# Rotary turns and latent norms placed inside the projection, one preparation stage and one attention list for two kinds of attention

## The diff under test

The rotary turns of NSA's queries and keys and of MLA's shared key, the norm of the latents and the gates' sigmoid become work of the projection stage: after job `n` an engine may get a piece of `Rotation`. The order of the projection's chunks is turned, so that keys, values, gates and latents (columns 1024 to 1719) come first and queries and compressed keys last. All that is left of NSA's and MLA's preparation is one stage, `prepare_stage`, with a fixed order of work on each engine; the shared MLA key is transposed once and copied eight times where it was transposed eight times. Both attentions are one list of 48 steps in one stage. The diff, cut to its core:

```diff
-IN2 = [(0, 512), (512, 1024), (1024, 1536), (1536, 1720)]
+IN2 = [(1024, 1536), (1536, 1720), (0, 512), (512, 1024)]
...
+        aside = beside and beside(ctx, evac_done)
+        if aside:
+            block.gpsimd(aside.gpsimd)
...
+                if aside:
+                    (aside.scalar if e == "act" else aside.vector)(eng, n)
...
-def rope_stage(k, name, spans, cos, sin):
...
+class Rotation:
...
+    def sync(self, sp):
...
+    def gpsimd(self, pool):
...
+    def scalar(self, act, n):
...
+        nc = self.k.nc
+        if n == 6:
+            act.wait_ge(self.evac_done["act"], 4)
+            act.wait_ge(self.evac_done["dve"], 4)
+            for i, v in enumerate(self.latents()):
+                for t in range(NT):
+                    nc.scalar.activation(self.o[:, 0, t * P:t * P + v.shape[2] // 2].bitcast(BF16), v[:, t, :], ACT.Square,
+                                         accum_out=self.ss[:, i, t:t + 1]).then_inc(self.summed, 1)
+                    act.wait_ge(self.summed, i * NT + t + 1)
+            for i, v in enumerate(self.latents()):
+                nc.scalar.activation(self.rms[:, i, :], self.ss[:, i, :], ACT.Sqrt, bias=self.k.eps[:], scale=1.0 / v.shape[2]).then_inc(self.rooted, 1)
+        if n == 14:
+            nc.scalar.activation(self.gates[:].rearrange("p t h n -> p t (h n)"), self.tok[:, :, GA:GA + 24], ACT.Sigmoid)
+    def turn(self, dve, v, r, cos, sin, dst=None):
...
+            dve.wait_ge(self.added, self.rounds)
+        ops.tensor_tensor(r[..., 0:half], v[..., half:], sin[..., 0:half].to_broadcast(shape[:-1] + [half]), ALU.mult).then_inc(self.turned, 1)
+        ops.tensor_tensor(r[..., half:], v[..., 0:half], sin[..., half:].to_broadcast(shape[:-1] + [half]), ALU.mult).then_inc(self.turned, 1)
+        dve.wait_ge(self.turned, 3 * self.rounds + 2)
+        ops.tensor_tensor(v, v, cos.to_broadcast(shape), ALU.mult).then_inc(self.turned, 1)
+        self.rounds += 1
+        dve.wait_ge(self.turned, 3 * self.rounds)
+        if dst is None:
+            ops.tensor_tensor(v, v, r, ALU.add).then_inc(self.added, 1)
+        else:
+            ops.tensor_tensor(dst, v.rearrange("p (g r) w -> p r g w", g=G2), r.rearrange("p (g r) w -> p r g w", g=G2), ALU.add).then_inc(self.added, 1)
+    def vector(self, dve, n):
...
+        if n == 9:
+            dve.wait_ge(self.rooted, 2)
+            nc.vector.reciprocal(self.inv[:], self.rms[:]).then_inc(self.inverted, 1)
+            dve.wait_ge(self.inverted, 1)
+            for i, v in enumerate(self.latents()):
+                nc.vector.tensor_tensor(v, v, self.inv[:, i].unsqueeze(2).to_broadcast(list(v.shape)), ALU.mult)
+            kr = self.tok[:, :, KR:KR + DR]
+            self.turn(dve, kr, self.r[:, 0:NT * DR].rearrange("p (t w) -> p t w", w=DR), k.cos_b[:], k.sin_b[:])
+        if n == 11:
+            dve.wait_ge(self.kw_added, 1)
+            dve.wait_ge(self.evac_done["act"], 6)
+            dve.wait_ge(self.evac_done["dve"], 6)
+            for t in range(NT):
+                q = self.tok[:, t, 0:H2 * DK2].rearrange("p (n w) -> p n w", w=DK2)
+                self.turn(dve, q, self.r[:].rearrange("p (n w) -> p n w", w=DK2), k.cos_a[:, t].unsqueeze(1), k.sin_a[:, t].unsqueeze(1),
+                          self.o[:, t, :].rearrange("p (r g w) -> p r g w", r=R2, w=DK2))
+        if n in (13, 15):
+            dve.wait_ge(self.evac_done["act"], (n + 1) // 2)
+            dve.wait_ge(self.evac_done["dve"], (n + 1) // 2)
+            for t in (n - 13, n - 12):
+                kk = self.tok[:, t, KC:KC + 512].rearrange("p (c x) -> p c x", c=2)[:, :, 0:P].rearrange("p c (n w) -> p c n w", w=DK2)
+                self.turn(dve, kk, self.r[:, 0:256].rearrange("p (c n w) -> p c n w", c=2, w=DK2), k.cos_a[:, t].unsqueeze(1).unsqueeze(1),
+                          k.sin_a[:, t].unsqueeze(1).unsqueeze(1))
...
-def compress_stage(k, l, tok, kcmp, vbd):
+def prepare_stage(k, l, tok, o, gates, pos, qT, ksT, mqT, mkT, mv):
...
+        ups = [("q", *j) for j in UPQ] + [("v", t) for t in range(NT)] + [("k", h) for h in range(H2)]
...
+            def up(n):
...
+            for i, c0 in enumerate((CQ, CQ + P, CKV)):
+                turn(bank[i], columns_of(tok, c0, P)).then_inc(lat_turned, 1)
+            for r in range(R2):
+                turn(bank[4 + r], columns_of(o, r * P, P)).then_inc(q_turned, 1)
+            turn(bank[3], columns_of(tok, KW, P)).then_inc(ks_turned, 1)
+            pe.wait_ge(lat_act, 1)
+            turn(bank[0], columns_of(tok, VC, P)).then_inc(kc_turned, 1)
+            pe.wait_ge(lat_dve, 1)
+            turn(bank[1], columns_of(tok, KC, P)).then_inc(kc_turned, 1)
+            pe.wait_ge(lat_act, 2)
+            turn(bank[2], columns_of(tok, KS, P)).then_inc(ks_turned, 1)
+            wait_chunk(k, pe, ("up", l))
+            up(0)
+            up(1)
+            pe.wait_ge(ks_taken, 1)
+            turn(bank[3], columns_of(tok, KR - DN, DQ)).then_inc(kr_turned, 1)
+            for n in range(2, 8):
+                up(n)
             pe.wait_ge(zeroed, 3)
             pe.wait_ge(placed, 4)
             for kv in "kv":
                 wait_chunk(k, pe, ("cmp", l, kv))
             for u in range(CB // 2):
                 for i in range(2):
...
+                    mm = nc.tensor.matmul(bank[0][64 * i:64 * i + 64, 0:CHID], x[i][:, u, :], w1[i][:, u, :], start=(u == 0), stop=(u == CB // 2 - 1))
+            for n in range(8, 12):
+                up(n)
             pe.wait_ge(activated, 1)
             for m in range(2):
+                tr = nc.tensor.transpose(bank[1][:, m * P:(m + 1) * P], hid[:, m * P:(m + 1) * P], k.ident[:])
             tr.then_inc(hid_turned, 1)
+            for n in range(12, 15):
+                up(n)
+            pe.wait_ge(small_loaded, 16 * 3)
...
+            for n in range(15, 20):
+                up(n)
+            pe.wait_ge(kcmp_made, G2)
+            pe.wait_ge(vbd_made, R2)
+            for t in range(NT):
+                for r in range(R2):
+                    for g, sc in enumerate((bank[2], bank[0])):
...
+            mm.then_inc(k.groups_done, 1)
+            pe.wait_ge(rot_added, 1)
+            for h in range(H2):
+                if h < 4:
+                    pe.wait_ge((up_act, up_dve)[h % 2], 9 + h // 2)
+                else:
+                    pe.wait_ge(mq_taken, h - 3)
+                turn(bank[4 + h % 4], columns_of(tok, h * DQ, DQ)).then_inc(mq_turned, 1)
+            pe.wait_ge(kr_spread, H2)
+            pe.wait_ge(vbd_made, 2 * R2)
+            for g, out in enumerate((bank[3], bank[1])):
+                pe.wait_ge(weighed, g + 1)
+                for t in range(NT):
+                    tr = nc.tensor.transpose(out[:, t * P:(t + 1) * P], s[g][:, t].rearrange("p r n -> p (r n)"), k.ident[:])
+                tr.then_inc(ca_turned, 1)
+            pe.wait_ge(mq_taken, H2)
+            for g in range(G2):
+                pe.wait_ge(ca_taken, g + 1)
+                for t in range(NT):
+                    mm = nc.tensor.matmul(ov[:, t, g * 256:(g + 1) * 256], pT[:, g, t * P:(t + 1) * P], vbd[:, g, :], start=True, stop=True)
+                mm.then_inc(valued, 1)
...
+            for i, gain in ((0, k.q_norm[:, l, 0:1]), (2, k.kv_norm[:, l, :])):
+                act.wait_ge(lat_turned, i + 1)
+                nc.scalar.activation(lat[:, i, :], bank[i], ACT.Copy, scale=gain).then_inc(lat_act, 1)
+            for r in (0, 2):
+                act.wait_ge(q_turned, r + 1)
+                nc.scalar.activation(qT[:, r, :], bank[4 + r], ACT.Copy, scale=SCALE).then_inc(q_act, 1)
+            for j, b in ((1, 3), (0, 2)):
+                act.wait_ge(ks_turned, 2 - j)
+                nc.scalar.activation(ksT[:, j, :], bank[b], ACT.Copy).then_inc(ks_taken, 1)
+            for n in (0, 2, 4, 6):
+                take_up(n)
+            act.wait_ge(kr_turned, 1)
+            for h in range(H2):
+                nc.scalar.activation(mkT[DN:DQ, h, :], bank[3][DN:DQ, :], ACT.Copy).then_inc(kr_spread, 1)
+            act.wait_ge(k.groups_done, cmp_done)
+            nc.scalar.activation(hid[:], bank[0][:, 0:CHID], ACT.Silu).then_inc(activated, 1)
+            for n in (8, 10, 12, 14):
+                take_up(n)
             act.wait_ge(made, 1)
...
+                nc.scalar.activation(kcmp[64 * g:64 * g + 64, :], bank[2][64 * g:64 * g + 64, g * CPAD:(g + 1) * CPAD], ACT.Copy).then_inc(kcmp_made, 1)
+            for n in (16, 18):
+                take_up(n)
...
+                nc.scalar.activation(s[g][:], s[g][:], ACT.Exp).then_inc(raised, 1)
+            for h in range(3):
+                take_q(h)
+            raise_scores(0)
+            for h in range(3, 6):
+                take_q(h)
+            raise_scores(1)
+            for h in range(6, 8):
+                take_q(h)
+            for g, b in enumerate((bank[3], bank[1])):
+                act.wait_ge(ca_turned, g + 1)
```

(178 more changed lines are left out.)

177 lines of the change are left out of this document (38 added, 139 removed).

## The computation

```python
for l in range(2):
    h = rms_norm(x, attn_norm[l])
    (q_a, k_c, v_c, k_s, v_s, k_w, v_w, g_a, c_q, c_kv, k_r) = split(h @ w_in[l], offsets)    # 1720 columns
    # "NSA": 8 query heads of 64 in 2 groups of keys
    q_a = rope(heads(q_a, 8), cos_a, sin_a)
    k_cmp = compress(rope(heads(k_c, 2)), cmp_pos_k[l], cmp_w1_k[l], cmp_w2_k[l])   # silu(flat @ w1) @ w2
    v_cmp = compress(heads(v_c, 2), cmp_pos_v[l], cmp_w1_v[l], cmp_w2_v[l])
    gates = sigmoid(g_a)
    o_a = gates0 * attend(q_a, k_cmp, v_cmp) + gates1 * attend(q_a, rope(k_s), v_s) + gates2 * attend(q_a, rope(k_w), v_w)
    # "MLA": 8 heads, queries and keys of 64 + 32, values of 64, from latents of 256 and 128
    q = rms_norm(c_q, q_norm[l]) @ w_q_up[l];  q[..., 64:] = rope(q[..., 64:], cos_b, sin_b)
    k_nope, v = split(rms_norm(c_kv, kv_norm[l]) @ w_kv_up[l])
    k = concat(k_nope, rope(k_r))
    o_b = causal_attention(q, k, v)
    x = x + concat(rms_norm(o_a), rms_norm(o_b)) @ w_out[l]
    x = x + square(relu(rms_norm(x, mlp_norm[l]) @ w_ff1[l])) @ w_ff2[l]
return rms_norm(x, final_norm)
```

## The kernel as it stood

| | |
|---|---|
| median of three executions | 3191.64 us |
| the profiled execution | 3195.7 us, span 3193.9 us |
| TensorE (PE) busy | 2815.0 us, 88% of the span |
| VectorE (DVE) busy | 1222.9 us, 38% |
| ScalarE (ACT) busy | 787.7 us, 25% |
| GpSimd (POOL) busy | 301.9 us, 9% |
| mean granted TensorE clock | 0.93 of full speed |

### Its profile

One profiled execution on the slowest core, in us unless ns is written; L12 is line 12 of the kernel. 1 busy time (PEld: TensorE's weight loads), 2 busy tenths in 40 slices (PEclk: granted clock), 3 DMA queues, 4 the chain that ended last, 5 costly groups with the idle time before them and its releaser, 6 DMA issues. The chain is left out here.

```text
span 3193.9 us, 55735 instructions
## 1 busy us (share of the span) xinstructions
PE 2815.0 (88%) x21332; PEld 1871.3 (59%) x21333; DVE 1222.9 (38%) x2466; ACT 787.7 (25%) x1646; POOL 301.9 (9%) x391
## 2 busy tenths in 40 slices
PE   5988675999999988999967788999999687999998
PEld 4975574333333323333346566788887565778886
DVE  2236544222222222222233564433433375544433
ACT  3225321101000000011121344422323144532322
POOL 1000000222222212222201000000000100000000
PEclk8999676999999989999988899999999788999999
DMA  6234007899999999799942200122221200022221
GB/s 190 81 115 170 1 14 286 352 409 397 406 407 408 392 411 407 283 398 408 407 136 79 62 1 27 53 103 83 106 104 56 90 18 27 1 80 106 106 79 53
DMA packets 182017, 583.85 MB, mean 183 GB/s; under 512 B 31764, under 2 KB 70868, under 8 KB 132644
## 3 DMA queue, kind: packets, MB, share of 16 engines
q1 hardware_dynamic: 160708, 557.25, 44.6%
q0 software_dynamic: 16992, 23.05, 3.3%
q10 hardware_dynamic: 4098, 0.49, 0.1%
HBM read 563.17 MB, written 17.56 MB: 182 GB/s over the span
## 5 line engine op out<-in xcount | busy, mean ns | idle before, releaser
L1880 PE MATMUL moe_up<-expert_w,mod 128*32 128x512 f32 x2040 | 245.7, 613 | 28.8 <-issue 19.5
L1880 PE MATMUL moe_up<-ring,mod 128*32 128x512 f32 x1696 | 209.6, 619 | 21.2 <-DMA ring<-in_exp_w_up 16.6
L1991 DVE TENSOR_TENSOR mod<-moe_up,mod 128x512 f32<-128x512 f32 x85 | 58.8, 692 | 440.8 <-PE moe_up L1880 439.9
L361 PE MATMUL mlp_bank<-hT_hi,mlp_w 128*128 128x512 f32 x512 | 199.4, 390 | 0.0
L362 PE MATMUL mlp_bank<-hT_lo,mlp_w 128*128 128x512 f32 x512 | 199.2, 389 | 0.0
L363 PE MATMUL mlp_bank<-hT_hi,mlp_w 128*128 128x512 f32 x512 | 199.2, 389 | 0.0
L361 PE MATMUL mlp_bank<-mlp_w,mlp_u_hi 128*128 128x512 f32 x512 | 199.2, 389 | 0.0
L362 PE MATMUL mlp_bank<-mlp_w,mlp_u_hi 128*128 128x512 f32 x512 | 199.2, 389 | 0.0
L363 PE MATMUL mlp_bank<-mlp_w,mlp_u_lo 128*128 128x512 f32 x512 | 199.2, 389 | 0.0
L403 ACT ACTIVATE mlp_w<-ring 128x1024 fp32r<-128x1024 f32 x128 | 125.1, 1052 | 207.6 <-PE mlp_bank L363 207.6
L1968 ACT ACTIVATE mod<-mod 128x256 f32<-128x256 f32 x85 | 35.4, 417 | 567.6 <-DVE mod L1993 567.6
(11 more groups left out here) (506 smaller groups left out, 5501.1 us busy)
## 6 DMA issues: line engine op xcount, KB each, us to landing
expert_w<-in_exp_w_up SPq DMA_DIRECT2D x97, 1024.0 KB
ring<-in_exp_w_up SPq DMA_DIRECT2D x75, 1024.0 KB
ring<-in_w_ff SPq DMA_DIRECT2D x32, 2048.0 KB, 8.9
expert_w<-in_exp_w_down SPq DMA_DIRECT2D x47, 1024.0 KB
ring<-in_exp_w_down SPq DMA_DIRECT2D x39, 1024.0 KB
moe_w<-in_exp_w_up SPq DMA_DIRECT2D x37, 1024.0 KB
ring<-in_ada_w SPq DMA_DIRECT2D x12, 2048.0 KB, 11.5
hT<-in_exp_w_up SPq DMA_DIRECT2D x24, 1024.0 KB
```

Of the source, the lines that this page charges most:

```text
L361: nc.tensor.matmul(out, lhsT.hi, rhs.hi, start=(i == 0), stop=False)
L1880: mm = nc.tensor.matmul(up[quarter[q], :], rowsT[:, c % 2, quarter[c // 2]], w[:, q], start=(c == 0), stop=(c == UPS - 1))
L1991: nc.vector.tensor_tensor(pre, up[:], bias_up, ALU.add).then_inc(up_taken, 1)
```

## Expected

TensorE was taken to bound projection, attentions and MLP, but not the two preparations. Per layer 4 + 60 + 8 = 72 us would replace 122.7, about 100 us in all: 3192 - 100 = 3092 us, range 3065 to 3122.

## Measured

Faster: a run takes 3.7% less time than it did.

The changed kernel takes 3079.9 us (median of five executions, 3075.49 to 3095.93) against 3207.24 us before (five executions, 3191.01 to 3208.65: the three above and two more): the ratio is 0.9625, with a 95% interval of 0.959 to 0.9659.

What follows compares the result with a forecast made beforehand.

Steps and rivals of the forecast that it cites:

- The preparations are not bound by TensorE, projection and attention are: Both layers: TensorE busy 54.28 of 57 us in the projection, but 30.77 of 67 and 35.01 of 45 in the preparations.
- About 4 us of turns stay behind the last product: End of the projection: turning the last two tiles of compressed keys stays behind its last product, about 4 us.
- 60 us of TensorE's work in the merged stage: Merged NSA and MLA preparation: products fill each other's waits, so TensorE's 65.8 us busy time becomes 60.
- Some 8 us of the compressed attention's chain stay bare, with TensorE idle: End of the preparation: query transposes fill the 15.9 us chain only in part, leaving perhaps 8 us bare.
- Waits in the fixed orders of the engines take about as much as the one list of attention steps saves: Per-engine work orders and merged attention list: the list saves a few us, and waits take about as much.
- The second layer is like the first: Second layer: assumed like the first, with its 122.7 us in which no attention and no projection runs.
- the 72 us a layer of the sum: Between projection and attention: 4 + 60 + 8 = 72 us a layer, in place of 122.7.
- where I wrote 100: Both layers together: a gain of about 50 us a layer, 100 in all.
- The case in which the merged stage runs at the lower clock throughout: Merged stage: engines waiting at every step or low clock throughout, over 125 us a layer, about 3200 us; slower chance 0.02.

## Review

### Why the prediction held, and where its sum was off

The main cause of the gain is that TensorE no longer stands still between projection and attention: its idle time there fell from 54.4 to 8.9 us a layer, 45.5 of the some 62 us that a layer got shorter in these stretches. Two steps of the change did most of that, and neither alone is half of the 127.2 us by which the second block got shorter. The first put the turns and norms behind the projection: TensorE's waits of 18.7 and 8.0 us for them became one of 4.0, and when this work alone was taken out into a stage of its own, 38.5 us came back. The second put products of one attention into the waits of the other (8.4 us ahead of the compression's products, 5.3 ahead of the transposes of the attention weights): when NSA's chain alone was put ahead of MLA's in the same stage, 32.4 us came back. The rest of the 62 us, 68.6 - 52.1 = 16.5 us of busy time, is the same kind of products done at a higher granted clock (0.94 in the merged stage, 0.68 and 0.84 in the two preparations before), and 28 transposes of the shared key fewer. Busy time times granted clock gives 31.06 x 0.68 + 37.55 x 0.84 = 52.7 us before and 52.08 x 0.94 = 49.0 after, so by this estimate some 13 of the 16.5 us are the clock.

When the attention list was cut in two, 6.0 us came back, and 84.5 when all three steps were undone together. Of the other 42.7 us the traces of before and of that last run put 25 (13 and 12 in the two layers) into MLA's own half, where the key is transposed once and its copies and the query turn run under the up products, and some 10 into NSA's half. Nine empty stages more in each layer cost 5.3 us, and transposing the key eight times again 3.4, each by one trace. What is left was not isolated.

- *The preparations are not bound by TensorE, projection and attention are.* Right: 45.5 of 62 us of the gain are idle time of the preparations, and the projection, with VectorE busy for 29.73 of 57 us where it was for 9.91, kept TensorE busy for 57.00 of 57 us.
- *About 4 us of turns stay behind the last product.* Right: 3.0 us of them after the last copy, and TensorE stood still for 4.0 us.
- *60 us of TensorE's work in the merged stage.* Over-sized: 52.1 us busy. I took the busy time of the old stretches nearly as it stood, though their clock was 0.68 and 0.84. A pair of the same compression products goes out every 0.21 us in the merged stage, at a granted clock of 1.00, and every 0.43 us at 0.50 behind a 6.9 us wait when the two chains are put one after the other. The Trainium skill, "TensorE: Matmul & The Clock Gate" (What's actually happening), says that the clock is 2.4 GHz or 1.2 GHz by how busy the engine has lately been; by that rule a filled wait also speeds up the products behind it, and the traces agree with their two spacings.
- *Some 8 us of the compressed attention's chain stay bare, with TensorE idle.* Over-sized: in its 17 us TensorE is busy for 12.08, so 5 us are bare.
- *Waits in the fixed orders of the engines take about as much as the one list of attention steps saves.* Missed: the list saved 6.0 us, and in the 40 us from the first transposes to the scores TensorE was busy for 39.90, so there was no such loss.
- *The second layer is like the first.* Right: from last copy to first maximum it took 61.0 us in the first layer and 61.5 in the second (2463.6 to 2525.1), and layer for layer the second block got 64.9 and 62.3 us shorter.

So the 72 us a layer of the sum were 61, the second block won 127 us where I wrote 100, and the time, 3079.9 us, came below the forecast of 3092 and inside 3065 to 3122. That it came so near is in part luck: the forecast started from 3192 us, the median before is 3207 with two executions more, and 3192 less the 127 us won would have been 3065, the edge of the range. The case in which the merged stage runs at the lower clock throughout did not come: its granted clock is 0.94.

### What to carry to other kernels

Before a chain of short stages is merged, add up the matrix engine's idle time in it and its busy time at the low clock: here both were won, 45.5 us and by estimate some 13 of the 62 us a layer. Look for a stage where the other engines are nearly idle and the matrix engine is full, and hide their work there; here some 19 us a layer (38.5 us in two) went behind the projection, and the projection did not get longer (90.0 us with this work, 90.4 without). A stage boundary was cheap in itself (some 0.3 us empty). Cutting the attention list in two, so that one chain runs dry and another starts, cost 3 us a layer.

### What the runs showed of the hardware

VectorE and GpSimd slow each other down. Before the change both turned at the same time. VectorE, and GpSimd beside it:

```profile
1743.02 1.48 DVE L2072 TENSOR_TENSOR rope_rot<-tok,sin_a 128x256 f32<-128x256 f32 x1
...
1746.42 5.68 DVE L2086 TENSOR_TENSOR nsa_q<-tok,rope_rot 128x512 f32<-128x512 f32 x4
```

```profile
1741.03 3.19 POOL L2077 TENSOR_TENSOR tok<-tok,cos_a 128x512 f32<-128x512 f32 x1
```

With GpSimd idle the first shape took VectorE 0.43 us in the changed kernel and the second, 1.42 us a piece above, 0.69 us; with VectorE idle (the run in which the turns stood in a stage of their own, the two chains one behind the other and the list in two) GpSimd's product took 1.27 us:

```profile
1747.52 1.27 POOL L2108 TENSOR_TENSOR tok<-tok,cos_a 128x512 f32<-128x512 f32 x1
```

The Trainium skill, "SBUF — State Buffer" (SBUF: two separate sides), says that the two share a port pair, and that when a VectorE instruction with two SBUF inputs meets a GpSimd instruction that reads SBUF, one holds it for its whole length while the other waits. These rows agree: VectorE's multiply, begun 1.2 us before GpSimd's product ended, ended 0.3 us after it. In the changed kernel's first layer it is met once more: four splits of weights on VectorE took 7.65 us, where the next four took 4.63, while GpSimd turned the keys `k_w`; TensorE was busy for 8.00 of those 8 us, so it cost nothing there.

The unchanged first block does not run at one clock. From 300 to 400 us, the profiled execution of before and that of after:

```profile
300.00:400.00 100.00, 73.38 (x492) 60.25 (x492) 61.86 (x151) 40.02 (x108) 2.05 (x2) 0.75 0.00 1
```

```profile
300.00:400.00 100.00, 81.61 (x434) 63.12 (x432) 50.81 (x132) 37.48 (x113) 2.05 (x2) 0.62 0.00 1
```

The same part of the program was granted 0.75 in one execution and 0.62 in the other, and the first block ended 27.4 us later. What decides it, no run here shows.
